# Output blocks, norm and the next opening in two halves of 256 tokens at every stage boundary

**Profiler page.** The page is one execution under the profiler, slowest core; times in us unless marked ns, Lnnn a source line. Parts: engine busy times, 40 slices in busy tenths (PEclk is TensorE's granted clock), DMA queues, the critical chain, the costliest instruction groups (busy, mean ns, idle before and its releaser), DMA issues.

```text
span 1902.4 us, 20144 instructions
## 1 busy us (share of the span) xinstructions
PE 1766.7 (93%) x7514; PEld 1334.9 (70%) x7514; DVE 925.5 (49%) x1391; ACT 758.3 (40%) x1261; POOL 949.7 (50%) x1108
## 2 busy tenths in 40 slices
PE   9999989989989889789999999998879899999996
PEld 6766557678767666467888888865445678888885
DVE  2153436766836888526623313366547554042344
ACT  4354464365464324644332312352333543222232
POOL 5433124458944453124655656569024456565562
PEclk9999999999999999889999999999889999999998
DMA  5221112222112221012333233311001222323231
GB/s 203 89 67 56 34 45 87 67 67 89 45 34 78 68 82 51 12 54 81 100 99 100 89 100 100 100 45 56 12 11 34 67 78 95 96 97 100 90 99 67
DMA packets 39697, 139.90 MB, mean 74 GB/s; under 512 B 4528, under 2 KB 4656, under 8 KB 39472
## 3 DMA queue, kind: packets, MB, share of 16 engines
q1 hardware_dynamic: 39600, 138.61, 22.8%
HBM read 136.50 MB, written 2.10 MB: 73 GB/s over the span
## 4 chain that ended last, share of the span: by engine, by line
PE 76%; DVE 11%; ACT 7%; POOL 3%; issue 2%; DMA 0%; SPq 0%; ACTq 0%; DVEq 0%; POOLq 0%
PE ps L643 18%; PE ps L645 17%; PE ps L644 17%; DVE ps L1888 2%; PE ps L706 2%; PE ps L683 2%; PE ps L684 2%; PE ps L685 2%; POOL wl L2817 2%; PE ps L663 1%; PE ps L669 1%; PE ps L660 1%; PE ps L1287 1%; PE ps L965 1%; ACT wh L746 1%
## 5 line engine op out<-in xcount | busy, mean ns | idle before, releaser
L2817 POOL TENSOR_TENSOR wl<-raw,wh 128x256 fp32r<-128x256 f32 x988 | 813.6, 854 | 827.3 <-ACT wh L746 820.8
L746 ACT ACTIVATE wh<-raw 128x1024 fp32r<-128x1024 f32 x246 | 259.9, 1057 | 551.9 <-PE ps L645 495.3
L643 PE MATMUL ps<-hh,wh 128*128 128x512 f32 x1068 | 438.6, 411 | 15.0 <-POOL wl L2817 5.2
L645 PE MATMUL ps<-hh,wl 128*128 128x512 f32 x1068 | 419.0, 392 | 0.0
L644 PE MATMUL ps<-hl,wh 128*128 128x512 f32 x1068 | 418.9, 392 | 0.0
L643 PE MATMUL ps<-mh,wh 128*128 128x512 f32 x632 | 262.8, 416 | 20.9 <-DVE ml L1916 3.5
L643 PEld LDWEIGHTS ps<-hh,wh 128*128 128x128 f32 x1068 | 202.3, 189 | 73.7 <-issue 14.9
L644 PE MATMUL ps<-ml,wh 128*128 128x512 f32 x632 | 250.9, 397 | 0.0
L645 PE MATMUL ps<-mh,wl 128*128 128x512 f32 x632 | 250.9, 397 | 0.0
L644 PEld LDWEIGHTS ps<-hl,wh 128*128 128x128 f32 x1068 | 202.6, 190 | 46.7 <-issue 7.0
L645 PEld LDWEIGHTS ps<-hh,wl 128*128 128x128 f32 x1068 | 202.2, 189 | 43.2
(11 more groups left out here) (477 smaller groups left out, 2426.2 us busy)
## 6 DMA issues: line engine op xcount, KB each, us to landing
raw<-in_w SPq DMA_DIRECT2D x246, 512.0 KB, 3.5
x<-in_x SPq DMA_DIRECT2D x8, 256.0 KB, 7.1
out<-x SPq DMA_DIRECT2D x8, 256.0 KB, 2.0
arena<-in_rope SPq DMA_DIRECT2D x3, 512.0 KB, 4.5
arena<-in_dec SPq DMA_DIRECT2D x1, 1024.0 KB, 6.7
mats<-in_mats SPq DMA_DIRECT2D x1, 576.0 KB, 8.0
raw<-in_w SPq DMA_DIRECT2D x2, 256.0 KB, 4.3
arena<-in_lw SPq DMA_DIRECT2D x1, 512.0 KB, 3.8
```

The source lines that it names most:

```text
L643: e.matmul(ps[b][:], a, xh, start=first, stop=False)
L645: e.matmul(ps[b][:], l, xh, start=False, stop=final).then_inc(pe.sem, pe.up(*step))
L746: e.activation(wh[:, n % NHL, :], raw[:, n % NRAW, :], ACT.Copy).then_inc(rounded.sem, rounded.up(n))
L2817: e.tensor_tensor(wl[:, n % NHL, cut(i, 2)], raw[:, n % NRAW, cut(i, 2)], wh[:, n % NHL, cut(i, 2)].bitcast(F32), SUB).then_inc(split.sem, ...
```

**Timings so far.**

| what | value |
|---|---|
| median of 3 runs | 1905.81 us (1905.01 to 1909.04) |
| profiled execution, its span | 1904.14 us, 1902.4 us |
| mean granted TensorE clock | 0.968 |
| TensorE matmul, weight load | 1766.7 us (93%), 1334.9 us (70%) |
| VectorE | 925.5 us (49%) |
| ScalarE | 758.3 us (40%) |
| GpSimd | 949.7 us (50%) |
| the 70 filler products of warm (L692) | 18.9 us busy |

**Reference program.**

```python
def sandwich(x, g_pre, g_post, fn):
    return x + rmsnorm(fn(rmsnorm(x, g_pre)), g_post)

def swiglu(h, w_gate, w_up, w_down):
    return (jax.nn.silu(h @ w_gate) * (h @ w_up)) @ w_down
...
    return jnp.einsum('bse,ed->bsd', mix.astype(w_out.dtype), w_out)
```

**Change tried.** The last four output blocks of a stage (the last two of a feed-forward stage) run twice, each time for 256 of the 512 tokens: all of them for the first 256 ("wa"), then all for the others ("wb"). Evacuation, squares, the sum, the norm, x's update, "hi" and "lo" of the next stage's tiles 0 to 2, and that stage's products with these tiles follow in the same halves; the first half of them is placed in the closing of the stage before. The fillers are gone. At the end of the last stage tiles 0 to 5 of x are updated in halves. Late blocks get banks of their own. The core of the diff:

```diff
+NB = 3
+LATE = {4: 4, 7: 2}
+def closing(nk, final=False):
+    def begun(k):
+        return [("fin", k, 0)] if final else coming(("nx", k, 0), ("hi", k, 0))
+    def rest(k):
+        return [] if final else coming(("lo", k, 0))
+    def products(k):
+        return [] if final else coming(("wo", k))
+    gs = [("o", d) for d in range(KT)]
+    whole, late = gs[:-LATE[nk]], gs[-LATE[nk]:]
+    out = groups(whole, nk, "oe")
+    before = out.pop()
+    for g in late:
+        out += merge([("wa", g, k) for k in range(nk)], [before])
+        before = ("oe", g, 0)
+    again = {g: [("wb", g, k) for k in range(nk)] for g in late}
+    out.append(before)
+    if nk == 4:
+        out += again[late[0]] + [("on", 0), ("oe", late[0], 1)] + begun(0) + [("oa", late[0])]
+        out += again[late[1]] + [("oe", late[1], 1)] + rest(0) + [("oa", late[1])] + again[late[2]] + [("oe", late[2], 1)]
+        out += again[late[3]] + [("oe", late[3], 1)] + begun(1) + rest(1)
+    else:
+        out += again[late[0]][:4] + [("on", 0)] + again[late[0]][4:] + begun(0) + [("oe", late[0], 1)] + rest(0) + begun(1)
+        out += again[late[1]] + [("oe", late[1], 1)] + rest(1)
+    out += products(0) + [("on", 1)] + begun(2) + rest(2)
+    for k in range(1, NB):
+        out += products(k)
+    if final:
+        out += [("fin", k, 0) for k in range(NB, FINAL)] + [("fin", k, 1) for k in range(FINAL)] + [("fin", k) for k in range(FINAL, KT)]
+    return out
+FINAL = 6
...
-        def warm(e, b):
-
-            claim(e, b)
-            for n in range(14):
-                e.matmul(ps[b][:], R("ident"), mats_exact[:, 0:4, :].rearrange("p a b -> p (a b)"), start=True, stop=True)
...
+                if h == 0:
+                    e.wait_ge(dve.sem, dve["acc", KT - 2, 0])
+                elif whole < KT - 2:
+                    e.wait_ge(dve.sem, dve["acc", KT - 3, 1])
+                e.matmul(ps[7][:, cols(h)], M("ones"), acc[:, cols(h)], start=True, stop=False)
+                if h:
+                    e.wait_ge(act.sem, act["oe", KT - 2, 1])
+                    e.matmul(ps[7][:, cols(h)], M("ones"), sqr[0][:, cols(h)], start=False, stop=False)
+                e.wait_ge(act.sem, act["oe", KT - 1, h])
+                e.matmul(ps[7][:, cols(h)], M("ones"), sqr[1][:, cols(h)], start=False, stop=True).then_inc(pe.sem, pe.up("on", h))
...
+        def open_half(e, stage, k, h):
+            s, gs = S[stage], OPENS[stage]
+            e.wait_ge(s.act.sem, s.act["hi", k, h])
+            for g in gs:
...
+                e.matmul(ps[bank(stage, g)][:, cols(h)], tile(stage, step)[0], hh[:, k, cols(h)], start=((k, h) == (0, 0)),
+                         stop=False, skip_group_check=True)
+            e.wait_ge(s.dve.sem, s.dve["lo", k, h])
...
+        def late_out(e, stage, step):
+            pe, (kind, g, k) = S[stage].pe, step
...
+            e.matmul(ps[b][:, cols(h)], a, mh[:, r, cols(h)], start=(k == 0), stop=False)
+            e.matmul(ps[b][:, cols(h)], a, ml[:, r, cols(h)], start=False, stop=False)
+            e.matmul(ps[b][:, cols(h)], l, mh[:, r, cols(h)], start=False, stop=(k == len(OUT_ROWS[stage]) - 1)).then_inc(pe.sem, pe.up(*(of if h else step)))
...
-            for d in range(KT):
-                update(e, "ffn1", S["ffn1"].dve, d, "last_")
```

More of the change, by code:

```diff
@@ L134, with at @@
 SQUARES = {3: (0, 1, 2, 3), 6: (4, 5, 6), 7: (7,)}
+NB = 3
 def opening(*gs):
-    out = [("nx", 0), ("hi", 0), ("nx", 1)]
+    even = gs == tuple(OPENS["even"])
+    def at(kind, k):
+        return [(kind, k) if even or k >= NB else (kind, k, 1)] if k < KT else []
+    out = at("nx", 0) + at("hi", 0) + at("nx", 1)
     for k in range(KT):
[L140 to L144, removed]
+        out += at("lo", k) + at("hi", k + 1) + at("nx", k + 2)
         out += [("w", g, k) for g in gs]
-        out += [("sq", n) for n in (SQUARES.get(k, ()) if gs == tuple(OPENS["even"]) else (k,))]
+        out += [("sq", n) for n in (SQUARES.get(k, ()) if even else (k,))]
     return out + [("rs",)]
@@ L153, with coming @@
 OPENS["ffn1"] = OPENS["ffn0"]
-def closing(nk):
-    return groups([("o", d) for d in range(KT)], nk, "oe") + [("on",)]
+LATE = {4: 4, 7: 2}
+OUT_ROWS = {"even": (4, 5, 6, 7), "odd": (0, 1, 2, 3), "diff": (0, 1, 2, 3), "ssm": (6, 7, 0, 1),
+            "ffn0": tuple(range(7)), "ffn1": tuple(range(7))}
+def coming(*steps):
+    return [("next", s) for s in steps]
+def closing(nk, final=False):
[28 more added lines that the diff above has]
+FINAL = 6
 GATES = [("sg", 0), ("sg", 1), ("sg", 2), ("rg", 0), ("rg", 1), ("rg", 2), ("rg", 3), ("sg", 3)]
@@ L281, in rows_of, with steps_ffn @@
     return out
-def steps_ffn(**besides):
+def steps_ffn(final=False, **besides):
     out = []
@@ L303, in steps_ffn @@
             out += groups([("d", third, d) for d in range(KT)], b - a, "de")
-    return out + closing(THIRDS[2][1] - THIRDS[2][0])
+    return out + closing(THIRDS[2][1] - THIRDS[2][0], final)
 def pair_rows(units):
@@ L372 @@
                                                                          f8=[("ds", 6)], f9=[("ds", 7)]),
-         "ssm": steps_ssm(), "ffn1": steps_ffn()}
+         "ssm": steps_ssm(), "ffn1": steps_ffn(final=True)}
 def weights(stage, g):
@@ L420, in weight_order @@
         for step in STEPS[stage]:
+            if step[0] == "wa":
+                step = ("w",) + step[1:]
             if step[0] == "w" or (step[0] == "vw" and stage == "ssm"):
@@ L513, in __call__, with once, cols @@
         return v.rearrange("p (a b) -> p a b", a=shape[0]) if len(shape) == 2 else v
+def once(step):
+    return ("w",) + step[1:] if step[0] == "wb" else step
+def cols(h=None):
+    return slice(0, T) if h is None else slice(256 * h, 256 * h + 256)
 def cut(i, n=1):
@@ L538 @@
 BEFORE = dict(zip(STAGES[1:], STAGES))
+AFTER = dict(zip(STAGES, STAGES[1:]))
 PARTED = {"even", "odd", "diff", "ffn0", "ffn1", "ssm"}
@@ L652, in open_products @@
                 step = ("w", g, k)
-                if k == 0:
+                if stage == "even" and k == 0:
                     claim(e, bank(stage, g))
@@ L659, in open_products @@
                     e.wait_ge(rounded.sem, rounded[0])
-                e.matmul(ps[bank(stage, g)][:], tile(stage, step)[0], hh[:, k, :], start=(k == 0), stop=False)
+                e.matmul(ps[bank(stage, g)][:], tile(stage, step)[0], hh[:, k, :], start=(k == 0), stop=False,
+                         skip_group_check=True)
             e.wait_ge(s.dve.sem, s.dve["lo", k])
             for g in gs:
-                e.matmul(ps[bank(stage, g)][:], tile(stage, ("w", g, k))[0], hl[:, k, :], start=False, stop=False)
+                e.matmul(ps[bank(stage, g)][:], tile(stage, ("w", g, k))[0], hl[:, k, :], start=False, stop=False,
+                         skip_group_check=True)
             for g in gs:
@@ L668, in open_products @@
                     e.wait_ge(split.sem, split["wl", n] if i + 2 >= SLOT or (k, g) == (KT - 1, gs[-1]) else split["part", n, i])
-                e.matmul(ps[bank(stage, g)][:], tile(stage, step)[1], hh[:, k, :], start=False, stop=(k == KT - 1)).then_inc(
-                    s.pe.sem, s.pe.up(*step))
+                e.matmul(ps[bank(stage, g)][:], tile(stage, step)[1], hh[:, k, :], start=False, stop=(k == KT - 1),
+                         skip_group_check=True).then_inc(s.pe.sem, s.pe.up(*step))
                 if k == KT - 1:
                     busy[bank(stage, g)] = (s.dve, ("e", g))
+        def open_half(e, stage, k, h):
+            s, gs = S[stage], OPENS[stage]
+            e.wait_ge(s.act.sem, s.act["hi", k, h])
+            for g in gs:
+                step = ("w", g, k)
+                if (k, h) == (0, 0):
+                    claim(e, bank(stage, g))
+                if h == 0 and (stage, step) in STARTS:
+                    e.wait_ge(rounded.sem, rounded[STARTS[stage, step]])
+                e.matmul(ps[bank(stage, g)][:, cols(h)], tile(stage, step)[0], hh[:, k, cols(h)], start=((k, h) == (0, 0)),
+                         stop=False, skip_group_check=True)
+            e.wait_ge(s.dve.sem, s.dve["lo", k, h])
+            for g in gs:
+                e.matmul(ps[bank(stage, g)][:, cols(h)], tile(stage, ("w", g, k))[0], hl[:, k, cols(h)], start=False, stop=False,
+                         skip_group_check=True)
+            for g in gs:
+                step = ("w", g, k)
+                n, i = divmod(PLACE[stage, step], SLOT)
+                if h == 0 and (i % 2 == 0 or (k, g) == (NB - 1, gs[-1])):
+                    last = i + 2 >= SLOT or (k, g) == (NB - 1, gs[-1])
+                    e.wait_ge(split.sem, split["wl", n] if last else split["part", n, i])
+                m = e.matmul(ps[bank(stage, g)][:, cols(h)], tile(stage, step)[1], hh[:, k, cols(h)], start=False, stop=False,
+                             skip_group_check=True)
+                if h:
+                    m.then_inc(s.pe.sem, s.pe.up(*step))
         def by_token(e, stage, step):
@@ L696, in pe_norms @@
```

(130 more changed lines are left out.)

**After the run.** About level: a run takes 0.26% more time than it did.

The kernel after takes 1911.67 us (median of 20 runs, 1907.20 to 1916.22), the kernel before beside it 1905.97 us (20 runs): 1.0026 of the time, 95% interval 1.0019 to 1.0032. It is slower by 5.7 us, where 18 us less were forecast.

What follows compares the result with a forecast made beforehand. TensorE, busy 93% of the span, bounds the kernel but waits at stage boundaries. Gains of 12 us (four boundaries), 2.5 us (after the feed-forward block) and 3.5 us (end) sum to 18 us: 1888 us, 8 times in 10 between 1879 and 1899.

Steps and rivals of the forecast that it cites:

- The bound: Boundary into the last feed-forward block: of 7.62 us, about 6.1 us is TensorE waiting or filler products; five boundaries some 30 us.
- What would be left of the waits: At each boundary, half-width VectorE updates and splits, 0.4 us and more apiece, leave TensorE 1.5 to 2 us of waits.
- The added products: At each boundary, 256-column products at 0.12 us: the 150 half products cost 1 us more.
- The norm's products: At each boundary, the extra ones product of the norm costs TensorE 0.2 us.
- the one into the ssm stage: Boundary after the feed-forward block: net gain 2.5 us, against about 3 us at each of the four others.
- The end: Program's end: halves move some 4 us of updates under products and second norm, lengthen the list about 1 us; gain 3.5 us.
- The rival named for the other side: Boundaries: 256-column products at 0.17 us, weight load not hidden; each loses 4 us, time about 1921 us; slower had 0.08.

**Why the prediction was wrong.**

**The main cause.** GpSimd's weight splits fell on the chain that the change wanted to hide (evacuation, norm, updates of x, split into hh and hl). At the boundary into the first feed-forward stage the kernel before splits two weight slots from 855.8 and 861.2 us, under the last output blocks, and GpSimd is then idle for 10.2 us, over the norm and the first updates. In the changed kernel the first pass over the late blocks uses up no slot, GpSimd is idle for 8.9 us in it, and the same two slots are split in the second pass, from 871.0 and 876.4 us, in the middle of the norm, the updates and the splits of the first half; further slots follow in the opening. Beside GpSimd, VectorE's half-width instructions with two operands in SBUF took for the most part 0.83 to 1.0 us instead of 0.42 to 0.48 us. With GpSimd's splits cut to 4 of 256 columns at the boundaries and all else left, the kernel took 1897.4 us, 14.3 us less than the changed kernel and 8.4 us less than the kernel before. With only the splits in the openings cut it took 1901.8 us; over the five boundaries that saves 6.3 of the 16.9 us that the full cut saves there (9.9 of 14.3 by the medians), so both groups of splits cost time, and their shares are known only roughly. The cut of all of them in the kernel before changed nothing that can be measured (1904.6 us).

The Trainium skill, page "SBUF — State Buffer", section "Who interferes with whom", says that a VectorE instruction with two SBUF inputs contends with a GpSimd instruction that reads SBUF. By that rule the updates and splits would be hit and the evacuation from PSUM spared; the trace agrees, with 0.48 us alone and 0.98 us beside a split for the first, and 0.42 us on average with and without the whole splits for the second.

**The bound: right in kind, a little large.** The prediction put 6.1 us of waits and fillers into the boundary into the last feed-forward stage, behind evacuation, norm, updates and splits. It counted one of the norm's two products with ones, at 0.86 us each; by the distances between products there were 5.3 to 5.4 us. They were there to be had: with the splits narrowed the changed kernel's five boundaries took 192.7 us, 11.5 us less than the 204.2 before, where 14.5 us had been forecast.

**What would be left of the waits: this step failed.** The prediction put 1.5 to 2 us of waits per boundary, from half-width instructions of "0.4 us and more apiece". It took their time from half of the full-width durations at the program's end (0.75 and 0.69 us), where GpSimd is idle, and did not ask what GpSimd would do at a boundary. The slow durations stood in the trace of the kernel before: 1.22 us at 875 us, beside a split. Measured: 5.3 us of waits at the boundary into the first feed-forward stage, after 5.4 us of waits and fillers before the change. With GpSimd's splits narrowed it was 1.6 us: the estimate was right for a chain alone, and the collision was what it missed.

**The added products: right in size.** Products of 256 columns follow each other every 0.12 us, so the 150 of a boundary cost 1.0 us more than the 75 whole ones, as said. The norm's products were undersized: five of half width at 0.43 us stand where two at 0.86 us stood, 0.43 us more where the prediction had 0.2 us. So TensorE has 1.4 us more to do per boundary, and at four boundaries the waits gave nothing back: these became 1.3 to 1.8 us longer. Only the one into the ssm stage gained, 0.5 us instead of 2.5.

**The end: right sign, too large.** 2.0 us instead of 3.5. After the last product's end 3.4 us are saved, but the 84 half products and the first half's norm products take 1.4 us more before it.

**The rival named for the other side: wrong.** The prediction feared a weight load that a 256-column product can't hide, at 0.17 us each. No run shows that: these products followed each other every 0.12 us, as its sum had it. The kernel became slower by another way.

**The clock: a side cost.** Dropping the fillers was not priced at all. Without them the old kernel took 1913.9 us, 8 us more than before, with the granted clock at 0.91 to 0.96 over every boundary. In the changed kernel the waits come in pieces, of at most 1.0 us at the four boundaries that stayed at a clock of 1.00 and of up to 1.3 us at the fifth, which had 0.96. With fillers put back into the waits that fifth one took 1.3 us less; the kernel took 1910.4 us, 1.2 us less, which alone is not clear of the noise.

**What stays open.** The boundaries and the end explain 3.3 us of a loss of 5.7 us (8.4 us between the two profiles). The rest lies inside stages, which differ by up to 3 us from one profile to another on unchanged code, and was not traced to a cause. Nor does the collision explain the whole miss: without it the change gained 8.4 us and not 18. Whole splits at a different time, away from the chain, were not tried. At three boundaries, the one into the first feed-forward stage among them, the program would let the first of the two go earlier: it needs only a block that is finished before the first pass, but stands behind that pass in the order of ScalarE and GpSimd.

**What to carry to other kernels.**

Before hiding a chain behind work, list what the other engines do in the time to which it is moved: here a first pass that uses up no buffers held rounding and splitting back until they fell on the chain. Price an instruction from rows where its neighbours are as busy as they will be; here one that reads two operands from SBUF while GpSimd splits needed the slow row, 1.22 us and not 0.75. Where that surcharge goes with the instruction, as in the rows below, halving an instruction pays it twice.

**What the runs showed of the hardware.**

Beside GpSimd's 128x256 splits of 0.8 us each, VectorE's instructions with two operands in SBUF took mostly 0.4 to 0.5 us more, at either width: 0.48 us became 0.98 and 0.43 became 0.83 at 256 columns, 0.75 became 1.23 and 0.69 became 1.10 at 512 columns. It is not always so much: one of 256 columns took 0.63 us beside a split. In these rows the surcharge goes with the instruction and not with its elements; why is not shown.

Fp32r products with a new weight tile each follow one another every 0.227 us at 512 columns, 0.12 us at 256 and, in the ssm stage, 0.11 us at 128, so halving 512 to 256 columns is nearly free here and the next halving is not.

One idle stretch of 3.7 us was followed by half the clock at every boundary of the old kernel without fillers. In the changed kernel, waits of 1.3 us and less with products between them, 5.3 us in all at one boundary, left it at full clock at four boundaries of five. That is no safe length: with the splits narrowed the boundary into the ssm stage had no wait above 0.7 us and still ran at 0.95.
